# Hybrid decoder trunk on eight cores: last block reordered, weight chunks issued elsewhere

## What was changed

In the last step of all (`st.nx is None`) TensorE takes the projection `u` and the convolution ahead of the neighbour's output projection, and ScalarE, VectorE and GpSimd are put in a matching order; the last layer norm's scale, SiLU and gate product are made by tiles of 128 rows, and each output tile waits for its own half. In the first block of layer 2 the layer norm scale of the block before comes ahead of the pooling work on VectorE. Four of the eight weight chunks of a layer, those of the next layer's first four projections, are issued in blocks 3 to 6, one each; before, they were issued in blocks 1 and 2 of layer 0, and from layer 1 on, two at the end of a layer and two in the first block of the following one.

```diff
+         "odd last": ("za", "zb", "gc", "v", "u", "conv", "O0", "O1", "gd", "mix"),
...
@@ TensorE, outproj
-                    pe.wait_ge(*S.yd.at(st.si))
+                    if st.nx is not None:
+                        pe.wait_ge(*S.yd.at(st.si))
+            if st.nx is None:
+                pe.wait_ge(*S.yd.at((st.si, ti)))
...
@@ TensorE, odd
-            outproj(st.prev, 0)
-            outproj(st.prev, 1)
-            if st.kind == "p":
+            if st.nx is None:
+                inproj(st, 4)
+                conv(st)
+                outproj(st.prev, 0)
+                ln_mean(st)
+                outproj(st.prev, 1)
+                ln_var(st)
+                inproj(st, 5)
+            else:
+                outproj(st.prev, 0)
+                outproj(st.prev, 1)
...
@@ ScalarE, odd
+            if st.nx is None:
+                bias_d(st)
+                post_square(st.prev, 0)
+                ln_square(st)
+                ln_dev(st)
+                post_square(st.prev, 1)
                 gd_silu(st)
...
@@ ScalarE, after the last step
-        ln_silu(steps[-1])
+        for ti in range(2):
+            ln_silu_half(steps[-1], ti)
...
@@ VectorE, new
+        def ln_scale_half(st, ti):
+
+            half = slice(ti * 128, (ti + 1) * 128)
+            YN = yn4(st)[:, :, half]
+            v.wait_ge(*S.lnb.at(st.si))
+            v.wait_ge(*S.ysq.at(st.si))
+            v.tensor_tensor(out=YN, in0=YN, in1=ML[:, half].unsqueeze(1).broadcast_to([128, 4, 128]), op=ALU.mult).then_inc(
+                *S.yn.up((st.si, ti)))
+
+        def y_d_half(st, ti):
+            half = slice(ti * 128, (ti + 1) * 128)
+            v.wait_ge(*S.yn1.at((st.si, ti)))
+            v.wait_ge(*S.sgd.at(st.si))
+            y_free(st)
+            v.tensor_tensor(out=YB[:, 4:8, half], in0=yn4(st)[:, :, half], in1=sgd4(st)[:, :, half], op=ALU.mult).then_inc(
+                *S.yd.up((st.si, ti)))
...
@@ VectorE, even
+            ln_scale(st.prev)
             v.wait_ge(*S.px.at(st.si))
...
-            ln_scale(st.prev)
             y_d(st.prev)
...
@@ VectorE, odd
-            h_rows(st.nx)
-            post_rows(st.prev, 0)
-            post_rows(st.prev, 1)
-            if st.kind == "s":
+            if st.nx is None:
                 gate(st)
...
+                bf_copy(st)
+                post_rows(st.prev, 0)
                 ln_center(st)
+                post_rows(st.prev, 1)
...
@@ VectorE, after the last step
-        ln_scale(steps[-1])
-        y_d(steps[-1])
+        for ti in range(2):
+            ln_scale_half(steps[-1], ti)
+        for ti in range(2):
+            y_d_half(steps[-1], ti)
...
@@ GpSimd
-            n0 = st.chunk0 + NSLOT
-            if st.begins and st.l:
-                n0 = st.chunk0 - 8 + NSLOT
...
             if st.ends:
                 for c in range(4):
-                    load_chunk(n0 + c)
+                    load_chunk(st.chunk0 + NSLOT + c)
             if st.par == 1:
                 v_scale(st)
             post(st.prev, 0)
+            if st.nx is None:
+                ln_pow(st)
             post(st.prev, 1)
-            if st.si in (1, 2):
-                load_chunk(6 + 2 * st.si)
-                load_chunk(7 + 2 * st.si)
-            if st.begins and st.l:
-                load_chunk(n0 + 6)
-                load_chunk(n0 + 7)
-            if st.ends:
-                load_chunk(n0 + 4)
-            if st.par == 1 and st.kind == "p":
+            if 3 <= st.b <= 6:
+                load_chunk(st.chunk0 + 5 + st.b)
+            if st.par == 1 and st.kind == "p" and st.nx is not None:
                 ln_pow(st)
-            if st.ends:
-                load_chunk(n0 + 5)
```

More of the change, by code:

```diff
@@ L99, in unit_table @@
     for st in steps:
-        for name in PESEQ["even" if st.par == 0 else "odd" if st.kind == "p" else "odd samples"]:
+        for name in PESEQ["even" if st.par == 0 else "odd samples" if st.kind == "s" else "odd" if st.nx is not None else "odd last"]:
             if name[0] != "O":
@@ L443, in odd @@
             v_rows(st)
-            outproj(st.prev, 0)
-            outproj(st.prev, 1)
-            if st.kind == "p":
+            if st.nx is None:
[10 more added lines that the diff above has]
+            if st.nx is None:
+                pass
+            elif st.kind == "p":
                 conv(st)
@@ L531, in h_evac, with bias_d @@
             copy(H[:, st.si % 2, :, ti * 128:(ti + 1) * 128], HT[:, :, :]).then_inc(*S.hev.up((st.si, ti)))
+        def bias_d(st):
+            YN = yn4(st)
+            a.wait_ge(*S.pp.at((st.si, "conv")))
+            if st.prev.par == 1:
+                a.wait_ge(*S.yd.at(st.prev.si))
+            elif st.l == 1:
+                a.wait_ge(*S.bias.at("all"))
+            for g in range(4):
+                ins = a.activation(out=YN[:, g, :], in_=u4(st, "conv")[:, g, :], func=AF.Identity, bias=CDB[:, st.i, g:g + 1])
+            ins.then_inc(*S.yn0.up(st.si))
         def ln_square(st):
             a.wait_ge(*S.yc.at(st.si))
-            a.wait_ge(*S.mso.at((st.prev.si, st.prev.nt - 1)))
+            a.wait_ge(*S.mso.at((st.prev.si, st.prev.nt - 1 if st.nx is not None else 0)))
             a.activation(out=g4(st, YSQ), in_=yn4(st), func=AF.Square).then_inc(*S.ysq.up(st.si))
@@ L552, in ln_silu, with ln_silu_half @@
             ins.then_inc(*S.yn1.up(st.si))
+        def ln_silu_half(st, ti):
+            YN = yn4(st)[:, :, ti * 128:(ti + 1) * 128]
+            a.wait_ge(*S.yn.at((st.si, ti)))
+            for g in range(4):
+                ins = a.activation(out=YN[:, g, :], in_=YN[:, g, :], func=AF.Silu, scale=CLG[:, st.i, g:g + 1],
+                                   bias=CLB[:, st.i, g:g + 1])
+            ins.then_inc(*S.yn1.up((st.si, ti)))
         def even(st):
@@ L605, in odd @@
             i = st.i
-            XE, YN = xe_hist(st), yn4(st)
+            XE = xe_hist(st)
             if st.kind == "s":
@@ L652, in odd @@
                 copy(DVN[:, 0:512], VS).then_inc(*S.vn_a.up(st.si))
-            post_square(st.prev, 0)
-            post_square(st.prev, 1)
-            if st.kind == "s":
-                gd_silu(st)
[L657 to L670, removed]
+            if st.nx is None:
[4 more added lines that the diff above has]
+                post_square(st.prev, 1)
+                gd_silu(st)
+            else:
+                post_square(st.prev, 0)
+                post_square(st.prev, 1)
+                if st.kind == "s":
+                    gd_silu(st)
+                bias_d(st)
+                h_evac(st.nx, 0)
+                h_evac(st.nx, 1)
+                if st.kind == "p":
+                    ln_square(st)
+                    gd_silu(st)
+                    ln_dev(st)
         pre_square(steps[0])
@@ L707, in post_rows, with bf_copy @@
             v.tensor_tensor(out=x, in0=x, in1=o, op=ALU.add).then_inc(*S.xn.up((st.si, ti)))
+        def bf_copy(st):
+            v.wait_ge(*S.yn0.at(st.si))
+            v.tensor_copy(out=g4(st, YBF), in_=yn4(st)).then_inc(*S.ybf.up(st.si))
         def ln_center(st):
@@ L898, in odd @@
                                    op1=ALU.mult).then_inc(*S.nmr.up(st.si))
-            h_rows(st.nx)
-            post_rows(st.prev, 0)
-            post_rows(st.prev, 1)
-            if st.kind == "s":
+            if st.nx is None:
                 gate(st)
-            v.wait_ge(*S.yn0.at(st.si))
-            v.tensor_copy(out=g4(st, YBF), in_=yn4(st)).then_inc(*S.ybf.up(st.si))
-            if st.kind == "p":
+                bf_copy(st)
+                post_rows(st.prev, 0)
                 ln_center(st)
-                gate(st)
+                post_rows(st.prev, 1)
+            else:
+                h_rows(st.nx)
+                post_rows(st.prev, 0)
+                post_rows(st.prev, 1)
+                if st.kind == "s":
+                    gate(st)
+                bf_copy(st)
+                if st.kind == "p":
+                    ln_center(st)
+                    gate(st)
             v.wait_ge(*S.pp.at((st.si, "mix")))
```

## The program it belongs to

```python
for l in range(DEPTH):                      # DEPTH = 4, D_MODEL = 1024
    if l % 2 == 0:  xp = even_layer(xp, ...); xs = even_layer(xs, ...)
    else:           xp = odd_layer(xp, ...);  xs = odd_layer(xs, ...)

def even_layer(...):
    z = rms_norm(x, pre_g) @ w_in                       # 1024 -> 6*512
    zb, zc, zh, ga, p, gb = split(z, 6)
    ya = zb * conv3(zc * zh) * silu(ga)
    yb = pool_scale * (W_grp @ (mean_w(p) - p)) * silu(gb)   # windows 2/4/8/16
    return x + rms_norm(concat(ya, yb) @ w_out, post_g)

def odd_layer(...):
    z = rms_norm(x, pre_g) @ w_in
    u, v, gc, za, zb, gd = split(z, 6)
    yc = u * (tril(w_s) @ layer_norm(v) + b_s) * silu(gc)    # chunks of 128
    yd = silu(layer_norm(dwconv31(za * sigmoid(zb)))) * silu(gd)
    return x + rms_norm(concat(yc, yd) @ w_out, post_g)
```

## The kernel as it stood

| | |
|---|---|
| time, median of 3 runs | 1211.48 us |
| profiled execution, its own time | 1221.6 us |
| span of its slowest core (cores: 1199.9 to 1220.6) | 1220.6 us |
| PE busy | 1111.8 us (91%) |
| DVE busy | 707.1 us (58%) |
| ACT busy | 475.7 us (39%) |
| POOL busy | 175.0 us (14%) |
| chain that ended last, by engine | PE 72%, DMA 11%, DVE 5%, ACT 4%, issue 4%, POOL 2% |
| a post-norm row pair on DVE, mean (L704 + L707) | 1291 ns + 1222 ns |
| BIG<-XEB, 287 KB, issue to landing | 5.2 us median, 64 issues |
| RING<-w_in, 1024 KB, issue to landing | 26.5 us median, 24 issues |

### One profiled run, no edit

One profiled execution on the slowest core, in us unless ns is written; L12 is line 12 of the kernel. 1 busy time (PEld: TensorE's weight loads), 2 busy tenths in 40 slices (PEclk: granted clock), 3 DMA queues, 4 the chain that ended last, 5 costly groups with the idle time before them and its releaser, 6 DMA issues.

```text
span 1220.6 us, 28053 instructions; the slowest of 8 cores (1199.9 to 1220.6 us)
## 1 busy us (share of the span) xinstructions
PE 1111.8 (91%) x10996; PEld 857.8 (70%) x11032; DVE 707.1 (58%) x1041; ACT 475.7 (39%) x761; POOL 175.0 (14%) x334
## 2 busy tenths in 40 slices
PE   3599989999899987999889999999989998799994
PEld 2477777777667765777667777777767776577772
DVE  3377876765445453555466677677635555455544
ACT  2233343343334442445443434333334434245432
POOL 2022110112111110111211213011211111011110
PEclk9799999999899997999999999999989999899997
DMA  9968841228992555234799233212693444724221
GB/s 162 177 148 145 181 141 35 70 89 129 212 222 71 123 141 147 77 109 122 126 178 169 75 96 119 91 64 86 100 208 85 107 133 110 179 75 109 75 70 41
DMA packets 71298, 146.41 MB, mean 120 GB/s; under 512 B 7264, under 2 KB 40928, under 8 KB 71136
## 3 DMA queue, kind: packets, MB, share of 16 engines
q1 hardware_dynamic: 37600, 110.80, 31.5%
q0 software_dynamic: 33568, 33.82, 21.1%
HBM read 115.57 MB, written 40.50 MB: 128 GB/s over the span
## 4 chain that ended last, share of the span: by engine, by line
PE 72%; DMA 11%; DVE 5%; ACT 4%; issue 4%; POOL 2%; SPq 1%; ACTq 0%; DVEq 0%; POOLq 0%
PE U L311 46%; PE U L341 13%; PE U L396 5%; DMA BIG<-XEB 5%; DMA RING<-w_in 3%; PE U L321 3%; PE HT L355 2%; SPq L1146 1%; DMA y_p<-XT 1%; DVE U L704 1%; ACT HB L504 1%; DMA XT<-y_p 1%; ACT BIG L550 1%; DMA XT<-xp 1%; DVE XT L707 1%
## 5 line engine op out<-in xcount | busy, mean ns | idle before, releaser
L311 PE MATMUL U<-H,RING 128*128 128x256 bf16 (+1 forms) x6336 | 689.9, 270 | 17.1 <-DMA RING<-w_in 8.0
L311 PEld LDWEIGHTS U<-H,RING 128*128 128x128 bf16 x6336 | 594.5, 99 | 90.2 <-issue 20.5
L341 PE MATMUL U<-RING,YB 128*128 128x512 bf16 x1070 | 241.7, 384 | 10.8 <-DVE YB L732 10.0
L341 PEld LDWEIGHTS U<-RING,YB 128*128 128x128 bf16 x1088 | 107.3, 99 | 139.6 <-issue 18.8
L704 DVE SCALAR_TENSOR_TENSOR U<-U,SM,GPOST 128x1024 f32<-128x1024 f32 x68 | 87.8, 1291 | 59.7 <-POOL SM L1009 59.2
L492 ACT ACTIVATE H<-HT 128x1024 bf16<-128x1024 bf16 x68 | 69.7, 1026 | 90.4 <-PE HT L355 90.4
L694 DVE SCALAR_TENSOR_TENSOR HB<-XT,SM,GPRE 128x1024 bf16<-128x1024 f32 x68 | 84.5, 1282 | 28.3 <-POOL SM L998 28.3
L521 ACT ACTIVATE T<-U 128x1024 bf16<-128x1024 f32 x68 | 69.5, 1021 | 70.5 <-PE U L341 67.6
L995 POOL TENSOR_SCALAR SM<-SM 128x2 f32<-128x2 f32 (+1 forms) x36 | 8.8, 243 | 609.5 <-ACT HB L504 609.5
L396 PE MATMUL U<-BIG,WP 128*32 128x256 bf16 (+1 forms) x2304 | 70.9, 287 | 23.4 <-DMA BIG<-XEB 21.0
L707 DVE TENSOR_TENSOR XT<-XT,U 128x1024 f32<-128x1024 f32 x68 | 83.1, 1222 | 7.1
(11 more groups left out here) (88 smaller groups left out, 864.4 us busy)
## 6 DMA issues: line engine op xcount, KB each, us to landing
y_p<-XT SPq DMA_DIRECT2D x64, 512.0 KB, 3.6
RING<-w_in POOLq DMA_DIRECT2D x24, 1024.0 KB, 26.5
XT<-y_p SPq DMA_DIRECT2D x48, 512.0 KB, 5.0
BIG<-XEB SPq DMA_DIRECT2D x64, 287.0 KB, 5.2
XT<-xp SPq DMA_DIRECT2D x16, 512.0 KB, 5.4
RING<-w_out POOLq DMA_DIRECT2D x8, 1024.0 KB, 40.0
BIG<-XEB SPq DMA_DIRECT2D x8, 608.0 KB, 10.8
GPRE<-norm_pre SPq DMA_DIRECT2D x4, 512.0 KB, 7.4
```

Source lines behind the costliest of these rows:

```text
L311: ins = pe.matmul(u4(st, name)[:, g, :], lhsT=RING[:, slot(st, c), k, g * 128:(g + 1) * 128], rhs=H[:, st.si % 2, k, 0:st.n], start=(k == ...
L341: ins = pe.matmul(un(st, name)[:, hf * 512:(hf + 1) * 512], lhsT=YB[:, k, ti * 128:(ti + 1) * 128], rhs=RING[:, slot(st, 6 + hf), k, :], s ...
```

## On the chip

Run time went up by 0.51%.

The changed kernel takes 1219.33 us (median of 18 runs) against 1212.44 us for the kernel before beside it; the ratio is 1.0051, with a 95% interval of 1.0037 to 1.0064. Where single runs of either lie far above its others they are left out of every ratio.

The account below looks back on a forecast made before the run. TensorE, busy for 91% of the span, was taken to bound the kernel, so only its waits could shrink. The terms 4 + 4 + 3 - 1 - 3 gave 7 us less: 1204.5 us, range 1198 to 1211.

Parts of the forecast that it names:

- the first block of layer 2 and what follows: Layer 2's start: early layer norm scale cuts the YB wait, some 4 us; chunks leaving the boundary, another 4 us.
- the boundary of layers 0 and 1: TensorE waits 21.0 us in five places for shifted convolution input; two follow the bunched chunks, 3 us expected from them.
- The later transposes' wait of 2.99 us: First block of layer 2: late x loads delay transposes, 32 slow matmuls follow; chunks leaving the boundary gain another 4 us.
- The chunks in blocks 3 to 6 meet the sample block's state loads: perhaps 1 us lost.: Weight chunks issued amid the layers meet the sample block's state loads; perhaps 1 us lost.
- the way to the other side: Chunks delay sample block loads 5 us in each of layers 0 to 2, boundaries give only 4: about 1225 us.
- I count the mix at about 1200 and the first half of YB at 1206.3: 3 us later.: Last step: centring behind the neighbour's row pair, second row pair ahead of the spatial mix; last output projection 3 us later.
- the term for the end: Last step: reordering makes the first half of YB, and so the end, 3 us later.

## Review

### Why the prediction was wrong

It forecast 7 us less; the kernel became slower by 0.51%, 6 to 7 us. The main cause is two losses that were both undersized: weight chunks loading beside the sample block of layer 1 cost 9.4 us, and the reordered last step costs 5.8 us, together 15.2 us, against 10.7 us gained at the layer boundaries. These sizes are means over eight cores from one execution of each kernel. They leave 4.5 us, the timed runs say 6.2 us, and the difference is within what such stretches scatter. With only these chunks moved to blocks 2, 5, 6 and 7 the kernel took 0.9966 of the time before; with the old last step alone put back it took 1.0005 of it; with the chunks moved and one VectorE operation of the last step swapped, 0.9942.

**The boundaries: sum right, shares wrong.** The prediction had 8 us for the first block of layer 2 and what follows, and 3 us for the boundary of layers 0 and 1. Measured were 5.1 and 5.6 us, 10.7 us against 11. Putting the layer norm scale back behind the pooling brought back a wait of 3.15 us and made the stretch about 2.4 us longer (1.8 to 3.2), not 4: the wait and the slow matmuls behind it do vanish, but the transposes of the next block, reached earlier, now wait 1.21 us for VectorE. The later transposes' wait of 2.99 us was read on the slowest core, and only two of the eight have one of that size; the mean gain of that stretch and the next over eight cores is 1.5 us, not 4. At the first boundary it was the other way round: in block 1 of layer 1 the last of the convolution's shifted copies lands 5.0 to 5.2 us after its issue, with fewer chunks in flight, where it took 9.1 to 11.1 us, and TensorE's wait at the convolution, 2.7 to 4.8 us over the cores, is gone. That stretch is 4.2 us shorter. No run moved these chunks back alone.

**The step that failed first: "The chunks in blocks 3 to 6 meet the sample block's state loads: perhaps 1 us lost."** It was a guess without a row behind it. In layers 0 and 2 it is even too high: their sample stretches changed by 0.02 us or less. There the state is asked for before the first of these chunks, and the stores beside a chunk take some 9 to 11 us (slowest core) with nobody waiting. In layer 1 it is 9.4 us. There the path goes through the queue: store of x, wait for it to land, loads of x, load of the convolution state, state copied by ScalarE, and only then TensorE's product for `v`. That chain had no slack before (TensorE already waited for it, 0.9 to 3.9 us over the cores), so all that the chunk adds is lost. With the chunk the store took 7.76 us, with the chunk moved away 3.93 us, and the wait ahead of `v` was 9.34 us in place of 4.56 (2.95 before the change; slowest core of each profile). Issuing the state load ahead of the loads of x won back 3.3 of the 7.0 us of the first stretch; the rest is the load itself, used 15.1 us after its issue while the chunk is in flight, and 9.0 us after it in layer 3, where none is. A second chunk, in the sample block, made the second of the next two stores take 13.36 us, against 6.6 us at most before; the gains of the v norm stood behind them, VectorE waited for these ahead of the centring, and that is the other 2.4 us. The prediction did name this as the way to the other side, 5 us in each of three layers; it is one layer, with 9.4 us. In layer 3, with no chunk left to load, the same stretches moved by no more than 0.6 us.

The Trainium skill, page "DMA: Bandwidth & Descriptors", section "Queues, rings and completion order", says that each DMA engine takes turns between its queues, a packet at a time. The trace agrees: GpSimd's chunk was issued 1 us ahead of SyncE's stores on another queue and landed 15.0 us later, and the first store had landed 6 us before it, in about twice its time, rather than waiting for the whole chunk.

**The second step: "I count the mix at about 1200 and the first half of YB at 1206.3: 3 us later."** The mix is the spatial mix on VectorE, YB what the last output projection reads. The order of events was right: the centring stood behind the neighbour's row pair and held up the variance. Left out was TensorE's clock. After standing 3.92 us it ran the last input projection at a granted clock of 0.53 and took 6.43 us, 2.8 us more than the 3.66 us that the same projection takes elsewhere. So the term for the end was 3 us and measured 5.8 us. Measured from the start of the projection `v`, the last output projection begins after 36.7 us (1165.87 to 1202.57) where it was 30.8 us (1172.44 to 1203.25): 5.9 us more, and 3 + 2.8 is 5.8. With the centring alone moved ahead of that row pair, wait and slow projection both vanished, and the stretch to the end went from 74.2 to 68.5 us. That is the old length (68.4 us), so taking the convolution first, with the tile halves, gives nothing even then: TensorE waits 7.51 us for YB ahead of the last output projection, where it waited 5.5 to 5.9 us before.

The Trainium skill, page "TensorE: Matmul & The Clock Gate", section "Part 1: The HAM clock gate", says that an idle TensorE falls to 1.2 GHz and comes back to 2.4 GHz under load. The granted clock agrees: 0.53 in the 6 us behind the wait of 3.92 us, 1.00 around the same projection when no wait stood ahead of it.

### What to carry to other kernels

Before moving large background loads, list the small transfers that TensorE already waits for, and follow each back through its in-order queue: a store whose landing releases a load counts as a part of every DMA behind it. Four loads that free a crowded boundary can cost as much where they land, if one of these chains passes there; one or two blocks away they cost nothing here. When work is moved ahead for the sake of one engine, follow the other engines' fixed order with it, and price each TensorE wait with the slower work that comes behind it.

### What the runs showed of the hardware

A 1 MB weight chunk issued 1 us ahead of two stores of 512 KB doubled the time of the second store, 3.93 to 7.76 us (over the cores 2.8 to 4.0 and 6.9 to 8.2 us), though they are on different queues. A load of 960 KB, in the same place of the queue, took 6.5 to 8.9 us without a chunk in flight and 12.2 to 14.9 us when it was issued 4 us behind one. So the order of the queue alone won back only a part of the chunk's cost.

A wait of 3.92 us cost TensorE another 2.8 us in the work behind it. Stretches in which TensorE waits for nothing, or always the same, repeat to 0.02 us in the mean of eight cores (29.20, 33.99 us), before and after. Those with DMA waits do not: the first stretch of layer 3, with the same code in all eight kernels, reads 34.5 to 37.1 us. So a difference in a quiet block can be trusted to a tenth of a microsecond, and one at a layer boundary only to a microsecond or so.
